# The q panel and the output gate's panel placed between the key heads of a decoder step

### Which function is being tuned?

```python
z = hn @ w_in                                  # a_u a_v b_x c_q c_k c_v c_o d_b d_c d_x, gates
q = heads(c_q); k = heads(c_k) * 128 ** -0.5; v = heads(c_v)
s = jnp.einsum('nthd,nshd->ntsh', qc, kc) * dmat
num = jnp.einsum('ntsh,nshd->nthd', s, vc) + inter[..., None] * jnp.einsum('nthd,nhed->nthe', qc, c)
den = jnp.sum(s, axis=2) + inter * jnp.einsum('nthd,nhd->nth', qc, nv)
hout = num / jnp.maximum(jnp.abs(den), jnp.exp(-m_t))[..., None]
c_new = decay[..., None, None] * c + jnp.einsum('nsh,nshe,nshd->nhed', wts, vc, kc)
y_c = sigmoid(c_o) * rms_normalised(hout) * mlstm_norm
out = jnp.concatenate([y_a, y_b, y_c, y_d], axis=-1) @ w_out      # then cross attention, ConvFFN, final norm
```

### Which lines change?

The q panel `U_Q` goes between kv(5) and kv(6) (the second and the third key head), the output gate's panel `U_O` between kv(6) and kv(7), and the stream of units is ordered so. The states and the transposes of the keys move with them; the scores move from the output gate's panel into that of d_c, the weighted sums from d_c into d_x. The q panel is gathered in bank 7, the gate's in bank 4, and kv(7) in bank 2.

```diff
--- before.py
+++ after.py
@@ -64,10 +64,12 @@
 RAW, SP = 7, 5
 
 U_GATE = [0, 3]
-U_KV = [(1, 4), (2, 5)] + [(n, n + 1) for n in range(6, 18, 2)]
+U_KV = [(1, 4), (2, 5)] + [(n, n + 1) for n in range(6, 14, 2)]
 U_Q = U_KV[-1][1] + 1
-U_O = U_Q + 8
-U_DC = U_O + 8
+U_KV.append((U_Q + 8, U_Q + 9))
+U_O = U_KV[-1][1] + 1
+U_KV.append((U_O + 8, U_O + 9))
+U_DC = U_KV[-1][1] + 1
 U_DX = U_DC + 8
 U_DB = U_DX + 8
 U_BX = U_DB + 8
@@ -426,9 +428,10 @@
         def eps(n=P):
             return cst[0:n, C_EPS:C_EPS + 1]
 
+        KV_BANK = [2, 4, 2, 4, 2, 4, 2, 2]
+
         def pair(j):
-            b = 2 + 2 * (j % 2)
-            return ps[:, b:b + 2, 0:TH]
+            return ps[:, KV_BANK[j]:KV_BANK[j] + 2, 0:TH]
 
         def two(ap):
             return ap.rearrange("p (a b) -> p a b", a=2)
@@ -717,25 +720,24 @@
             act.wait_ge(f_arg, 4)
             nc.scalar.activation(d_t[:, :, :, :], d_t[:, :, :, :], ACT.Exp).then_inc(f_fun, 1)
             nc.scalar.activation(d_s[:, :, :], d_s[:, :, :], ACT.Exp).then_inc(f_fun, 1)
-            for i in range(6, 8):
-                kv(i)
-
             def panel_out(n, u, bank, tokens):
 
                 ready(u + 8)
                 nc.scalar.activation(z[0:tokens, n, 0:GW], ps[0:tokens, bank, :], ACT.Copy).then_inc(z_ready, 1)
 
             act.wait_ge(v_tr, H)
-            panel_out(0, U_Q, 2, NQ)
+            panel_out(0, U_Q, 7, NQ)
+            kv(6)
             ready(U_O + 8)
-            nc.scalar.activation(og[:, :], ps[0:NQ, 3, :], ACT.Sigmoid, scale=rs_c[0:NQ, RS_Q:RS_Q + 1]).then_inc(o_sig, 1)
-            past(U_DC + 2)
+            nc.scalar.activation(og[:, :], ps[0:NQ, 4, :], ACT.Sigmoid, scale=rs_c[0:NQ, RS_Q:RS_Q + 1]).then_inc(o_sig, 1)
+            kv(7)
+            panel_out(1, U_DC, 4, NDX)
+            past(U_DX + 2)
             act.wait_ge(h_ready, 1)
             for h in range(H):
                 nc.scalar.activation(u_t[:, P * h:P * h + P], h_t[:, h, :], ACT.Square, accum_out=h_ss[:, h:h + 1]).then_inc(h_sq, 1)
             act.wait_ge(h_sq, H)
             nc.scalar.activation(h_ss[:, :], h_ss[:, :], ACT.Sqrt, bias=eps(NQ), scale=1.0 / P).then_inc(h_root, 1)
-            panel_out(1, U_DC, 4, NDX)
             act.wait_ge(panel_tr, TURNED["q"])
             panel_out(0, U_DX, 5, NDX)
             past(U_DB + 5)
@@ -972,7 +974,7 @@
                 return nc.tensor.transpose(dst, src, ident(n))
 
             def halves_of(j):
-                b = 2 + 2 * (j % 2)
+                b = KV_BANK[j]
                 return [(ps[:, b, 0:TH], 0, TH), (ps[:, b + 1, 0:TH], TH, T)]
 
             def gates(k, last):
@@ -1001,7 +1003,7 @@
             nc.tensor.matmul(ps[:, 7, 0:TH], ones(), sq_sum[:, TH:T], start=True, stop=True).then_inc(ssq, 1)
 
             def kv(i):
-                pe.wait_ge(kv_out, i - 1)
+                pe.wait_ge(kv_out, i - 1 if i < 7 else i)
                 for v in range(2):
                     still(U_KV[i][v], halves_of(i), a_hi, a_lo, 8 * v, v == 0, v == 1)
 
@@ -1017,6 +1019,8 @@
 
             def keys_by_token(h):
                 pe.wait_ge(kv_out, H + h + 1)
+                if h == 3:
+                    pe.wait_ge(q_ready, 1)
                 if h:
                     pe.wait_ge(k_done, 2 * h)
                 else:
@@ -1067,20 +1071,11 @@
             values_by_token(3)
             pe.wait_ge(g_cols, 5)
             to_all(7, int_row, bc_out)
+            pe.wait_ge(int_ready, 1)
+            panel(U_Q, [(ps[0:NQ, 7, :], Q0, T)], a_hi, a_lo,
+                  {2: lambda: keys_by_token(0), 5: lambda: state(0), 6: lambda: keys_by_token(1)})
             kv(6)
-            keys_by_token(0)
-            kv(7)
-            state(0)
-            keys_by_token(1)
-
-            def q_hook(h):
-                state(h)
-                if h + 1 < H:
-                    keys_by_token(h + 1)
-
-            pe.wait_ge(kv_out, 7)
-            panel(U_Q, [(ps[0:NQ, 2, :], Q0, T)], a_hi, a_lo,
-                  {1: lambda: q_hook(1), 4: lambda: q_hook(2), 7: lambda: q_hook(3)})
+            state(1)
 
             def turn_panel(n, bank, tokens, count, event):
                 pe.wait_ge(z_ready, count)
@@ -1089,7 +1084,7 @@
                 m.then_inc(event, 1)
 
             def q_turn():
-                pe.wait_ge(k_done, 2 * H)
+                pe.wait_ge(k_done, 2 * 3)
                 turn_panel(0, 0, NQ, 1, panel_tr)
 
             def scores(hs):
@@ -1100,14 +1095,18 @@
                     if b == 6:
                         pe.wait_ge(staged, 2 * H)
                     if b == 7:
-                        pe.wait_ge(int_ready, 1)
+                        pe.wait_ge(z_ready, 1)
+                    if b == 0:
+                        pe.wait_ge(k_done, 2 * H)
                     for t in range(CH):
                         nc.tensor.matmul(ps[:, b, NQ * t:NQ * t + NQ], k_t[:, h, P * t:P * t + P], q_t[:, h, :], start=True, stop=True)
                     nc.tensor.matmul(ps[0:NT, b, CH * NQ:CH * NQ + NQ], k_t[:, h, SMP:T], q_t[:, h, :],
                                      start=True, stop=True).then_inc(s_done, 1)
 
-            panel(U_O, [(ps[0:NQ, 3, :], Q0, T)], a_hi, a_lo,
-                  {2: q_turn, 5: lambda: scores((0, 1)), 7: lambda: scores((2, 3))})
+            pe.wait_ge(kv_out, 6)
+            panel(U_O, [(ps[0:NQ, 4, :], Q0, T)], a_hi, a_lo,
+                  {1: lambda: keys_by_token(2), 4: lambda: state(2), 6: q_turn})
+            kv(7)
 
             def weighted(b):
 
@@ -1171,9 +1170,11 @@
                     m = nc.tensor.matmul(ps[:, 6, NQ * h:NQ * h + NQ], wp[:, h, :], pooled_t[:, h, :], start=True, stop=True)
                 m.then_inc(yb_done, 1)
 
+            pe.wait_ge(o_sig, 1)
+            panel(U_DC, [(ps[0:NDX, 4, :], D0, T)], a_hi, a_lo,
+                  {1: lambda: keys_by_token(3), 3: lambda: state(3), 5: lambda: scores((0, 1)), 7: lambda: scores((2, 3))})
             pe.wait_ge(kv_out, 8)
-            panel(U_DC, [(ps[0:NDX, 4, :], D0, T)], a_hi, a_lo, {1: lambda: weighted(0), 2: lambda: weighted(1)})
-            panel(U_DX, [(ps[0:NDX, 5, :], D0, T)], a_hi, a_lo, {2: turn_dc})
+            panel(U_DX, [(ps[0:NDX, 5, :], D0, T)], a_hi, a_lo, {1: lambda: weighted(0), 2: lambda: weighted(1), 4: turn_dc})
             pe.wait_ge(z_ready, 1)
             panel(U_DB, [(ps[0:NQ, 2, :], Q0, T)], a_hi, a_lo, {2: turn_dx, 5: turn_yc})
             pe.wait_ge(o_sig, 1)
@@ -1495,28 +1496,31 @@
                 copy(st_p[:, h % 2, :], ps[:, 6, 0:E1]).then_inc(staged, 1)
                 stt(st_s[:, h % 2, :], c_smp[:, h, :], bc_int[:, h, NQ - 1:NQ], ps[:, 6, E1:2 * E1], ALU.mult, ALU.add).then_inc(staged, 1)
 
+            past(U_Q + 2)
+            key_tok(0)
+            past(U_Q + 5)
+            stage(0)
+            past(U_Q + 6)
+            key_tok(1)
             past(U_KV[6][1])
-            key_tok(0)
-            past(U_KV[7][1])
-            stage(0)
-            key_tok(1)
-            past(U_Q + 1)
             stage(1)
+            past(U_O + 1)
             key_tok(2)
-            past(U_Q + 4)
+            past(U_O + 4)
             stage(2)
-            key_tok(3)
-            past(U_Q + 7)
-            stage(3)
-            past(U_O + 2)
+            past(U_O + 6)
             dve.wait_ge(panel_tr, TURNED["q"])
             tt(q_t[:, :, :], heads(ps[:, 0, 0:H * NQ], NQ), over_heads(rs_b[:, Q0:T], NQ), ALU.mult).then_inc(q_ready, 1)
             dve.wait_ge(q_ready, 1)
             tt(q_int[:, :, :], q_t[:, :, :], bc_int[:, :, :], ALU.mult).then_inc(q_ready, 1)
-            past(U_O + 5)
+            past(U_DC + 1)
+            key_tok(3)
+            past(U_DC + 3)
+            stage(3)
+            past(U_DC + 5)
             for h in range(H):
                 if h == 2:
-                    past(U_O + 7)
+                    past(U_DC + 7)
                 dve.wait_ge(s_done, h + 1)
                 b = S_BANK[h]
                 tt(d_t[:, h, :, :], heads(ps[:, b, 0:CH * NQ], NQ), d_t[:, h, :, :], ALU.mult).then_inc(p_ready, 1)
@@ -1534,7 +1538,7 @@
             for h in range(H):
                 m = ts(h_t[:, h, :], num[:, h // 2, h % 2, 0:P], r_den[:, h:h + 1], None, ALU.mult)
             m.then_inc(h_ready, 1)
-            past(U_DC + 4)
+            past(U_DX + 4)
             dve.wait_ge(h_root, 1)
             order(nc.vector.reciprocal(h_ss[:, :], h_ss[:, :]))
             dve.wait_ge(h_ready, 1)
@@ -1548,7 +1552,7 @@
                 tt(y_lo[:, y0:y0 + H, :], heads(ps[:, bank, 0:H * NQ], NQ), y_hi[:, y0:y0 + H, :], ALU.subtract).then_inc(y_lo_done, 1)
 
 
-            past(U_DX + 2)
+            past(U_DX + 5)
             dve.wait_ge(panel_tr, TURNED["dc"])
             d_rs = over_heads(rs_b[:, D0:T], NDX)
             tt(dc[:, :, :], heads(ps[:, 0, 0:H * NDX], NDX), d_rs, ALU.mult).then_inc(dc_ready, 1)
```

### What does the profiler show before the change?

The page is one execution under the profiler, slowest core; times in us unless marked ns, Lnnn a source line. Parts: engine busy times, 40 slices in busy tenths (PEclk is TensorE's granted clock), DMA queues, the critical chain, the costliest instruction groups (busy, mean ns, idle before and its releaser), DMA issues.

```text
span 781.5 us, 10432 instructions; the slowest of 8 cores (772.5 to 781.5 us)
## 1 busy us (share of the span) xinstructions
PE 739.6 (95%) x3861; PEld 518.7 (66%) x3861; DVE 634.9 (81%) x662; ACT 527.0 (67%) x651; POOL 291.4 (37%) x255
## 2 busy tenths in 40 slices
PE   4899999999999879999999899999999999999975
PEld 3899998675676437977656566655666666656643
DVE  3978335849967799676499899989999999989876
ACT  4944133558747787465498687877888887877675
POOL 1000001100401340100018777493957759483841
PEclk9999999999999999999799999999999999999999
DMA  8963225999999998998899999999999999999992
GB/s 243 328 219 89 80 88 169 217 305 329 327 309 326 339 296 286 319 284 276 285 317 344 316 344 323 336 339 317 341 323 335 327 336 337 327 341 312 313 343 88
DMA packets 62330, 224.12 MB, mean 287 GB/s; under 512 B 7547, under 2 KB 7625, under 8 KB 61744
## 3 DMA queue, kind: packets, MB, share of 16 engines
q1 hardware_dynamic: 59920, 216.91, 85.9%
q0 software_dynamic: 2208, 6.48, 2.9%
q10 hardware_dynamic: 152, 0.07, 0.0%
HBM read 221.95 MB, written 1.48 MB: 286 GB/s over the span
## 4 chain that ended last, share of the span: by engine, by line
PE 71%; DMA 11%; DVE 9%; ACT 3%; POOL 3%; issue 2%; SPq 0%; POOLq 0%; ACTq 0%; DVEq 0%
PE ps L959 39%; PE ps L941 14%; PE ps L1316 11%; DVE w_lo L1362 7%; DMA w_raw<-in_wall 5%; ACT w_hi L657 2%; DMA early_raw<-in_wall 2%; DMA more_raw<-in_wall 2%; PE ps L972 2%; DVE m_lo L1655 1%; DMA x_tok<-in_x_tok 1%; PE ps L983 1%; PE ps L1277 1%; POOL st_out L608 1%; PE ps L1105 0%
## 5 line engine op out<-in xcount | busy, mean ns | idle before, releaser
L1362 DVE TENSOR_TENSOR w_lo<-w_raw,w_hi 128x1024 fp32r<-128x1024 f32 (+1 forms) x136 | 178.7, 1345 | 58.0 <-ACT w_hi L657 57.1
L657 ACT ACTIVATE w_hi<-w_raw 128x1024 fp32r<-128x1024 f32 (+2 forms) x138 | 143.0, 1047 | 93.4 <-PE ps L941 42.3
L1362 DVE TENSOR_TENSOR w_lo<-early_raw,w_hi 128x1024 fp32r<-128x1024 f32 (+1 forms) x136 | 173.3, 1310 | 24.1 <-ACT w_hi L657 19.7
L657 ACT ACTIVATE w_hi<-early_raw 128x1024 fp32r<-128x1024 f32 (+1 forms) x136 | 140.4, 1047 | 42.4 <-PE ps L959 31.4
L959 PE MATMUL ps<-w_hi,c_hi 128*74 128x512 f32 (+1 forms) x368 | 145.2, 395 | 4.4 <-DVE w_lo L1362 3.5
L959 PE MATMUL ps<-w_hi,c_lo 128*74 128x512 f32 (+1 forms) x368 | 143.5, 390 | 0.0
L959 PE MATMUL ps<-w_lo,c_hi 128*74 128x512 f32 (+1 forms) x368 | 143.2, 389 | 0.0
L1362 DVE TENSOR_TENSOR w_lo<-more_raw,w_hi 128x1024 fp32r<-128x1024 f32 (+1 forms) x77 | 108.0, 1433 | 4.4 <-ACT w_hi L657 3.7
L657 ACT ACTIVATE w_hi<-more_raw 128x1024 fp32r<-128x1024 f32 (+1 forms) x77 | 79.2, 1037 | 18.4 <-PE ps L959 11.0
L959 PE MATMUL ps<-w_hi,a_all 128*74 128x512 f32 (+4 forms) x288 | 91.0, 397 | 0.5 <-DVE w_lo L1362 0.5
L941 PE MATMUL ps<-a_all,w_hi 128*128 128x260 f32 x512 | 84.0, 287 | 1.4 <-DVE w_lo L1362 1.4
(11 more groups left out here) (341 smaller groups left out, 1207.1 us busy)
## 6 DMA issues: line engine op xcount, KB each, us to landing
w_raw<-in_wall SPq DMA_DIRECT2D x134, 512.0 KB, 15.4
early_raw<-in_wall SPq DMA_DIRECT2D x130, 512.0 KB, 17.1
more_raw<-in_wall SPq DMA_DIRECT2D x70, 512.0 KB, 18.1
mk_t<-in_wall SPq DMA_DIRECT2D x16, 512.0 KB, 17.2
mv_t<-in_wall SPq DMA_DIRECT2D x16, 512.0 KB, 17.6
prob_raw<-in_wall SPq DMA_DIRECT2D x9, 512.0 KB, 18.3
kc<-in_wall SPq DMA_DIRECT2D x8, 512.0 KB, 17.5
vc<-in_wall SPq DMA_DIRECT2D x7, 512.0 KB, 17.9
```

Of the source, the lines that this page charges most:

```text
L657: nc.scalar.activation(dst, src, ACT.Copy).then_inc(hi_ready, 1)
L1362: tt(w_lo[:, n % SP, 0:w], raw_of(n), w_hi[:, n % SP, 0:w], ALU.subtract).then_inc(lo_ready, 1)
```

### How long did it take before?

| what | value |
|---|---|
| median of 3 runs | 788.22 us (783.65 to 820.74) |
| profiled execution, its own time | 783.34 us |
| its span, slowest core | 781.5 us |
| spans of the 8 cores | 772.5 to 781.5 us |
| granted TensorE clock | 0.984 to 0.993 |
| PE / DVE / ACT / POOL busy | 95% / 81% / 67% / 37% |
| HBM read | 221.95 MB, 286 GB/s over the span with writes |

### Did it help?

The kernel needs nearly the same time, 0.42% more.

Over 12 executions the changed kernel has a median of 787.91 us (784.77 to 805.59), the kernel before 785.15 us (783.23 to 820.74). The ratio, for which the one slow execution of each (805.59 and 820.74 us) is left out, is 1.0042, 95% interval 1.0026 to 1.0059: slower by 0.42%, which is 3.3 us of 785; the two medians are 2.8 us apart.

A forecast was written before the change was run, and what follows sets the result against it. The prediction took TensorE to bound the stretch in which the change acts, its work unchanged. From 785 us it took 3 for stocked weights and added 2 for new waits (bank 1, late splits 1): 784.0 us, range 777 to 793.

The forecast's parts named there:

- TensorE bounds the stretch, and its work stays as it is: Between 88 and 148 us TensorE shows no gap; up to the end of the mixers' panels its summed work is unchanged.
- Idle DMA time beside the key heads is used: Beside the two key heads with a panel ahead, perhaps 8 us of idle DMA time is used, worth five units at most.
- The stock of weights gained by that is worth 3 us: Weight units stocked by 249 us save 3 us of the 9.05 us that TensorE starves between 260 and 300 us.
- 1 us for the q panel's start behind the broadcast, in the same bank: The q panel begins right behind a broadcast that ScalarE must read from the same bank: 1 us of new wait.
- 1 us for late splits, at the start of the q panel: Exponentials and masks have five split units as cover in place of two whole key heads: 1 us for late splits.
- The rival that each of some eight moved hooks waits 2 us: Each moved hook finds its VectorE step late and TensorE waits about 2 us: 801 us; slower by over 2% had 0.04.
- That a delay is carried to the end: Implicit in the sum: the 2 us of new waits on TensorE were added in full to the kernel's 785 us.

### Why was the prediction wrong?

The changed kernel is 0.42% (3.3 us) slower, where 1 us faster was forecast. VectorE makes the low part of every unit of weights (a split), and TensorE cannot start a unit before its split has ended; the time by which the split is early is the lead. The main cause: moving the output gate's panel pushed the weighted sums and the normalisation of the heads, which use up the whole lead in both kernels, eight units towards VectorE's d_c and d_x work and GpSimd's convolution behind it. From the normalisation to the d_x work VectorE had 18 us before and 9 us after. At the last unit of the d_b panel the lead was back at 2.98 us before and only at 1.38 us after. The d_x work and GpSimd's convolution then take 2.4 us of it (before, 2.98 to 0.62 us), and TensorE, which bounds this stretch, received units late, in the d_b panel and in b_x.

- **TensorE bounds the stretch, and its work stays as it is.** Right. From the fourth value head to the last input panel's Gelu every core took 174.1 to 174.2 us before and 176.6 to 176.7 us after, with the same products; the 2.45 us are waits.
- **Idle DMA time beside the key heads is used.** Right as a mechanism: in 99.6 to 127 us the DMA engines went from 0.23 to 0.71 busy.
- **The stock of weights gained by that is worth 3 us.** Wrong, and the step that turned the direction: with it at nothing, the same sum gives 785 + 2 = 787 us. Between 255 and 400 us neither ScalarE nor VectorE waits once for a unit of weights, in either kernel (core 5); their only DMA waits are for the token rows and the memory. TensorE's loss at 260 to 300 us is VectorE's (busy 38.28 of 40 us before), and was 8.9 us after where it was 9.05 before. The lead of the DMA engines was given back too: from 206 to 249 us they were 0.94 busy where they had been 1.00. Behind 400 us ScalarE does wait for units of weights, but as long with the change as without it: 18.5 us after, 18.6 us before (core 5). The same prediction had named both facts, the load of the token rows and the busy VectorE, and still paid the stock 3 us.
- **1 us for the q panel's start behind the broadcast, in the same bank.** Right in kind: the q panel starts 0.58 us late because ScalarE has to read the broadcast out of bank 7. With the broadcast put ahead of the second key head this wait was gone, but a key step behind it came late instead.
- **1 us for late splits, at the start of the q panel.** Mis-sized and misplaced. The five split units did cover the exponentials there. Late units cost about 1.9 us more than before (2.45 - 0.58), 90 to 110 us further on. The late unit right behind the normalisation is not new: it costs 0.6 us after and 0.7 us before. New are a second one behind it, and the slow units in b_x. With the two mask multiplications (0.46 us each) taken out of VectorE's squeezed stretch the 2.45 us fell by 0.75, and the second late unit was gone; with four of GpSimd's five convolution steps left out they fell by 1.15, and the slow units in b_x were gone. The three parts lie at different places of TensorE's timeline, and 0.58 + 0.75 + 1.15 = 2.48 is the whole, though no kernel had all three taken out. With the gate's panel put back and only the q panel moved, the loss was 0.9 us of which 0.58 is the bank, the lead at the last d_b unit was 2.99 us again, and the time was 0.21% above before.
- **The rival that each of some eight moved hooks waits 2 us.** It had the right side and the wrong size: hooks waited little (the fourth key's state about 0.2 us), the splits behind them more.
- **That a delay is carried to the end** had been assumed and holds within the scatter: the kernel before with TensorE delayed by 3.55 us at the same place took 3.4 us longer (1.9 to 4.9). Of the 3.55 us, 2.1 are added products and the rest is a granted clock of 0.50 around their end.

A tempting other cause was tested and fell: VectorE waits 2.0 to 3.3 us for the load of the norm's gain, the longest new wait of VectorE for a DMA. With that load issued two states earlier the wait is gone and nothing else moves (176.65 us, 0.39% above before), because TensorE's weighted sums let VectorE catch up before it mattered.

The slow splits themselves are not new. The kernel before has them too, at 199 to 210 us (1.71 and 1.70 us, then 7.16 us for five), without a late unit, since VectorE had its lead back by then. The Trainium skill (SBUF — State Buffer, Who interferes with whom) says that a VectorE instruction with two SBUF inputs contends with a GpSimd instruction that reads SBUF. The trace agrees on the contention: a split has two SBUF inputs, and takes 1.21 us without and up to 1.84 us beside GpSimd's products (up to 1.86 us before).

What stays open: 2.45 us at the last input panel became 3.3 us at the end (interval 2.0 to 4.6 us), and the kernels between had 0.9 to 1.7 us of stretch and 1.1 to 2.8 us of time. Part of the larger number at the end is the clock: in 8 of the changed kernel's 12 executions two or four cores had a mean granted clock of 0.94 to 0.96, against 0.978 and more on the others. The kernel with the gain loaded early has the same stretch as the change; its seven executions in which every core had 0.97 or more took 786.2 us in the mean, and 27 such of the kernel before, taken beside them, 783.9 us: 2.3 us more, near the 2.45. Why cores get the lower clock, and whether the change has a part in it, is not known. With GpSimd's steps left out the same comparison gives 2.6 us for 1.3 us of stretch, so the end is not fully accounted for. That the distance between the normalisation and the d_x work is the cause is shown by the lead read unit by unit and by putting the gate's panel back, which also moves the scores; the distance alone was not varied, and neither was the pause of ScalarE in the normalisation that uses the lead up.

### What carries over to other kernels?

When an engine runs its queue in order, a block of small work costs more than its own time: it uses up the lead that covers the next block. Here the block was the normalisation, during which ScalarE waited 3.87 us for VectorE and then loaded a table (1.28 us), and the lead fell by 6.3 us in one unit. Before moving one block later, look at the distance to the next one that stayed, and at whether the pace between them is fast enough to rebuild the lead (here splits in a row start every 1.14 us against 1.38 us a unit of TensorE, 0.24 us won per unit). And a fuller buffer is worth only what the stages behind it wait for that buffer: read that wait first, and if it is nil, pay nothing.

### What did the runs show of the hardware?

- VectorE's subtraction of 128 x 1024 fp32 with both inputs in SBUF took 1.21 us alone, and 1.47 to 1.84 us beside GpSimd products of 1.55 to 1.74 us running one behind the other. The two engines took turns: with the change the slow splits ended at 204.08, 205.70, 207.48, 209.11 and 210.87 us, each 1.07 to 1.09 us after a GpSimd product had ended (203.00, 204.63, 206.39, 208.02 and 209.79 us; core 5). The split that began at 201.24 us, ahead of the first product (201.27 us), took 1.22 us.
- A wait of TensorE costs more than its idle entry: 0.39 us of listed idle time was 0.6 us between the starts, and 0.43 us was 0.6, as products of 0.39 us otherwise start every 0.23 us.
- Around the end of 26 products of 4 x 128 x 74 in a row TensorE's granted clock fell to 0.50 (1.2 GHz) for about 3.4 us on six cores and 6.8 us on two; with 8 of them at the same place it stayed at 1.00 on all eight. The lower level cost about 1.5 us on the six cores and 3 us on the two.
- The stretch that TensorE bounds repeated within 0.1 us on eight cores, while the executions of one kernel scattered by about 5 us.
